# Layer norm statistics taken whole from VectorE's running sums in a two-layer encoder step

## The diff under test

The fp32 matmuls of the statistics go, except for half 1 of the last norm. VectorE adds chunks 6 and 7 of both halves to YS and QS; ScalarE and VectorE split the sums into high and low parts, for half 0 first x and then its squares, for half 1 both at once inside the loop over the chunks. TensorE works five of the eight tiles of chunk 6, half 1, before it sums half 0, and sums half 1 after the fifth chunk of `quad`. The low part of the third weight chunk behind a norm is formed by VectorE, right behind the head of half 0, instead of GpSimd.

```diff
@@ gpsimd
-            after_norm = [CBASE["win"] + 3, CBASE["cq"] + 3, CBASE["f2"] + 3]
+            after_norm = [CBASE[p] + e for p in ("win", "cq", "f2") for e in (2, 3)]
...
-                    if j in by_vector or j in after_norm or (l and j == CBASE["f1"] + 3):
+                    if j in by_vector or j in after_norm or (l and j - CBASE["f1"] in (2, 3)):
@@ tensor, quad
-                        if c == 3 and between is not None:
-                            between()
                         if c == 4:
                             pe.wait_ge(lo_ready[s], at_ + 1)
                             for k in range(4):
                                 low(3, 0, k)
                         if c >= 4:
                             one(3, 0, c)
+                        if c == 4 and between is not None:
+                            between()
@@ tensor, norm_sums(n, h)
-                pe.wait_ge(S["stats_ready"], 2 * n + 2 - h)
+                whole = h == 0 or n < 4 * L - 1
                 for i in (0, 1):
+                    pe.wait_ge(S["stats_ready"], 3 * n + (3 if h else i + 1))
                     out = PS[:, 4 + 2 * i + h, 0:TH]
                     mm(out, ONESR[:, :], SUMS_[:, (2 + i) * T + h * TH:(2 + i) * T + (h + 1) * TH], True, False)
-                    mm(out, ONESR[:, :], SUMS_[:, i * T + h * TH:i * T + (h + 1) * TH], False, False)
+                    m = mm(out, ONESR[:, :], SUMS_[:, i * T + h * TH:i * T + (h + 1) * TH], False, whole)
+                    if whole:
+                        m.then_inc(S["st_q"] if i else S["st_s"], 1)
@@ tensor, norm_last(l, i, h)
                 if h and 4 * l + i < 4 * L - 1:
-                    k = 2 * (4 * l + i)
-                    pe.wait_ge(S["pair_ok"], k + 1)
-                    mm(PS[:, 5, 0:TH], ONES, Y67[:, :], False, True).then_inc(S["st_s"], 1)
-                    pe.wait_ge(S["pair_ok"], k + 2)
-                    mm(PS[:, 7, 0:TH], ONES, SQ[0][:, hs(1)], False, True).then_inc(S["st_q"], 1)
+                    norm_sums(4 * l + i, 1)
                     return
@@ tensor, second_half and proj_end
-                norm_last(l, i, 0)
                 for p, (j, tiles) in enumerate(parts):
                     part(l, j, of(1, tiles), w_used[j % SLOTS])
-                    if p == 0:
+                    if p == 0 and 4 * l + i == 4 * L - 1:
                         norm_sums(4 * l + i, 1)
...
+                (j, tiles), rest = parts[0], parts[1:]
+                part(l, j, of(1, tiles[:5]))
                 norm_sums(n, 0)
-                second_half(l, n_of[name], parts)
+                second_half(l, n_of[name], [(j, tiles[5:])] + rest)
@@ scalar, layer_norm
                     square_last(j, 0, 1)
+                    sum_hi(n, 0)
+                    sum_hi(n, 1)
...
                         if not last and c == 3:
                             hi_to(c0 + 3)
+                        if not last and c == 4:
+                            sums_hi(n, 1)
                         if not last and c == 5:
                             means(1)
@@ scalar, proj_out
                         if m == KC - 3:
-                            sums_hi(4 * l + n, 1)
                             square_last(n, 0, 0)
-                            sums_hi(4 * l + n, 0)
@@ vector, layer_norm
+                def chunk_low(e):
+                    l_, j_ = (l, j1 + e) if j1 < CHUNKS else (l + 1, e)
+                    s, n_ = chunk_at(l_, j_)
+                    ve.wait_ge(hi_ready[s], n_ + 1)
+                    settle(ve)
+                    tt(WL[s][:, :], WR[s][:, :], WH[s][:, :].bitcast(F32), ALU.subtract).then_inc(lo_ready[s], 1)
+
+                def sum_lo(i_):
+                    ve.wait_ge(S["sums_hi"], 3 * n + i_ + 1)
+                    settle(ve)
+                    tt(SUMS_[:, i_ * T:i_ * T + TH], LN_[:, i_ * T:i_ * T + TH],
+                       SUMS_[:, (2 + i_) * T:(2 + i_) * T + TH].bitcast(F32), ALU.subtract).then_inc(S["stats_ready"], 1)
+
                 residual_last(0, 0)
                 ve.drain()
-                tt(YS[:, hs(0)], YS[:, hs(0)], Yf[:, ch(m6, 0)], ALU.add)
+                tt(YS[:, hs(0)], YS[:, hs(0)], Yf[:, ch(6, 0)], ALU.add)
                 ve.wait_ge(S["sq_last"], split(l, i, 0, 0))
                 settle(ve)
-                tt(QS[:, hs(0)], QS[:, hs(0)], SQ[m6 % 2][:, hs(0)], ALU.add)
+                tt(QS[:, hs(0)], QS[:, hs(0)], SQ[0][:, hs(0)], ALU.add)
+                residual_last(0, 1)
+                ve.drain()
+                tt(YS[:, hs(0)], YS[:, hs(0)], Yf[:, ch(7, 0)], ALU.add)
                 ve.drain().then_inc(S["sums_ok"], 1)
-                ve.wait_ge(S["sums_hi"], 2 * n + 1)
+                ve.wait_ge(S["sq_last"], split(l, i, 0, 1))
                 settle(ve)
-                sums_lo(1)
-                ve.wait_ge(S["sums_hi"], 2 * n + 2)
-                settle(ve)
-                sums_lo(0)
-                residual_last(0, 1)
+                tt(QS[:, hs(0)], QS[:, hs(0)], SQ[1][:, hs(0)], ALU.add)
+                ve.drain().then_inc(S["sums_ok"], 2 if last else 1)
+                sum_lo(0)
+                sum_lo(1)
                 head(0)
+                if not last:
+                    chunk_low(2)
...
                     if g == 2:
                         residual_last(1, 0)
+                        ve.drain()
+                        tt(YS[:, hs(1)], YS[:, hs(1)], Yf[:, ch(6, 1)], ALU.add)
                     if g == 3:
                         residual_last(1, 1)
                         ve.drain()
-                        tt(Y67[:, :], Yf[:, ch(6, 1)], Yf[:, ch(7, 1)], ALU.add).then_inc(S["pair_ok"], 1)
+                        tt(YS[:, hs(1)], YS[:, hs(1)], Yf[:, ch(7, 1)], ALU.add)
                     if g == 4:
                         ve.wait_ge(S["sq_last"], split(l, i, 1, 1))
                         settle(ve)
-                        tt(SQ[0][:, hs(1)], SQ[0][:, hs(1)], SQ[1][:, hs(1)], ALU.add).then_inc(S["pair_ok"], 1)
+                        tt(QS[:, hs(1)], QS[:, hs(1)], SQ[0][:, hs(1)], ALU.add)
+                        ve.drain()
+                        tt(QS[:, hs(1)], QS[:, hs(1)], SQ[1][:, hs(1)], ALU.add)
+                        ve.drain().then_inc(S["sums_ok"], 1)
+                    if g == 5:
+                        ve.wait_ge(S["sums_hi"], 3 * n + 3)
+                        settle(ve)
+                        sums_lo(1)
                     if g == 5 and not last:
...
+                        chunk_low(3)
```

More of the change, by code:

```diff
@@ L166, in build @@
         XH = place("XH", KC * T + PAD, F32R)
-        XL0 = at[0]
         XL = place("XL", KC * T + PAD, F32R)
-        Y67 = nc.alloc_sbuf_tensor_at("Y67", [128, TH], F32, offset=XL0 + (7 * T + TH) * 4)
         Yf = place("Y", KC * T)
@@ L326, in build @@
         names = ("const_in small_in x_in0 x_in1 x_in2 x_in3 x_hi x_ready mem_in mem_hi mem_ready "
-                 "group_end h_ready ff_sum ff_hi ff_lo ff_mm ff_part ff_copy y_upd y_sq q_add sums_ok sums_hi stats_ready half_mm y_last sq_last pair_ok st_s st_q st_rd moments var rstd ln_d y_fin "
+                 "group_end h_ready ff_sum ff_hi ff_lo ff_mm ff_part ff_copy y_upd y_sq q_add sums_ok sums_hi stats_ready half_mm y_last sq_last st_s st_q st_rd moments var rstd ln_d y_fin "
                  "caches_in gla_in pooled pool_mm pool_hi pool_lo kr_ready krp_ok krot_mm "
@@ L615, in norm_sums @@
             def norm_sums(n, h):
-                pe.wait_ge(S["stats_ready"], 2 * n + 2 - h)
+                whole = h == 0 or n < 4 * L - 1
                 for i in (0, 1):
+                    pe.wait_ge(S["stats_ready"], 3 * n + (3 if h else i + 1))
                     out = PS[:, 4 + 2 * i + h, 0:TH]
                     mm(out, ONESR[:, :], SUMS_[:, (2 + i) * T + h * TH:(2 + i) * T + (h + 1) * TH], True, False)
-                    mm(out, ONESR[:, :], SUMS_[:, i * T + h * TH:i * T + (h + 1) * TH], False, False)
+                    m = mm(out, ONESR[:, :], SUMS_[:, i * T + h * TH:i * T + (h + 1) * TH], False, whole)
+                    if whole:
+                        m.then_inc(S["st_q"] if i else S["st_s"], 1)
             def norm_last(l, i, h):
                 if h and 4 * l + i < 4 * L - 1:
-                    k = 2 * (4 * l + i)
-                    pe.wait_ge(S["pair_ok"], k + 1)
-                    mm(PS[:, 5, 0:TH], ONES, Y67[:, :], False, True).then_inc(S["st_s"], 1)
-                    pe.wait_ge(S["pair_ok"], k + 2)
-                    mm(PS[:, 7, 0:TH], ONES, SQ[0][:, hs(1)], False, True).then_inc(S["st_q"], 1)
+                    norm_sums(4 * l + i, 1)
                     return
-                direct = list(enumerate(SPLIT[i]))[1 - h:]
+                direct = list(enumerate(SPLIT[i]))
                 for g, m in direct:
@@ L1382, in square_last, with sum_hi @@
                     f(SQ[m % 2][:, hs(h)], Yf[:, ch(m, h)], ACT.Square).then_inc(S["sq_last"], 1)
+                def sum_hi(n, i):
```

(45 more changed lines are left out.)

## The program it belongs to

```python
def trunk_layer(x, ...):
    g, b = lw['ln_g'], lw['ln_b']
    x = layer_norm(ALPHA * x + 0.5 * swiglu(x, lw['w_ffn1_in'], lw['w_ffn1_out']), g[0], b[0])
    mix, ... = token_mixing(x, ...)
    x = layer_norm(ALPHA * x + mix, g[1], b[1])
    x = layer_norm(ALPHA * x + memory_attend(x, mem_k, mem_v, lw['mem_w_q'], lw['mem_w_o']), g[2], b[2])
    x = layer_norm(ALPHA * x + 0.5 * swiglu(x, lw['w_ffn2_in'], lw['w_ffn2_out']), g[3], b[3])
```

## Where the time went without the edit

| what | value |
|---|---|
| median of 3 runs | 2755.16 us (2754.96 to 2755.76) |
| profiled execution, its own time | 2756.9 us |
| its span in the trace | 2755.1 us |
| TensorE matmul busy | 2727.7 us, 99% |
| VectorE busy | 1799.2 us, 65% |
| ScalarE busy | 1172.5 us, 43% |
| GpSimd busy | 523.5 us, 19% |
| granted clock of TensorE | 0.999 of full speed |
| matmul's longest wait for a low part of x | 7.6 us, once, in all 7.6 us |

### Profiler output for the unedited kernel

One profiled execution on the slowest core, in us unless ns is written; L12 is line 12 of the kernel. 1 busy time (PEld: TensorE's weight loads), 2 busy tenths in 40 slices (PEclk: granted clock), 3 DMA queues, 4 the chain that ended last, 5 costly groups with the idle time before them and its releaser, 6 DMA issues.

```text
span 2755.1 us, 53787 instructions
## 1 busy us (share of the span) xinstructions
PE 2727.7 (99%) x21630; PEld 2637.4 (96%) x21630; DVE 1799.2 (65%) x2824; ACT 1172.5 (43%) x1840; POOL 523.5 (19%) x220
## 2 busy tenths in 40 slices
PE   8999999999999999999999999999999999999998
PEld 8999998799999899999999999987999998999998
DVE  6777666655446478777687776566554364777775
ACT  4344454522345363433454434544223453634344
POOL 0000023134372220000300001331443622100002
PEclk9999999999999999999999999999999999999999
DMA  4333322022362123233233333221233621233232
GB/s 156 103 97 93 100 82 93 24 93 92 94 214 77 44 83 98 89 102 94 88 93 97 95 96 96 82 85 40 85 94 93 214 70 51 83 98 92 93 100 71
DMA packets 75771, 257.94 MB, mean 94 GB/s; under 512 B 10704, under 2 KB 15696, under 8 KB 74256
## 3 DMA queue, kind: packets, MB, share of 16 engines
q1 hardware_dynamic: 68432, 240.66, 28.2%
q10 hardware_dynamic: 7104, 13.94, 1.4%
HBM read 246.70 MB, written 7.87 MB: 92 GB/s over the span
## 4 chain that ended last, share of the span: by engine, by line
PE 94%; DVE 3%; DVEq 1%; issue 1%; ACT 1%; ACTq 0%; DMA 0%; POOL 0%; PEldq 0%
PE PS L490 93%; DVE LNT L1766 1%; PE PS L895 0%; DVE SUMS L1766 0%; DVE O L1769 0%; PE PS L1193 0%; DVE SC L2278 0%; DVEq L2498 0%; DVEq L2290 0%; ACT LNT L1255 0%; DVE P L2298 0%; DVE Y L1769 0%; DMA WR<-in_w 0%; ACTq L1563 0%; DVEq L2087 0%
## 5 line engine op out<-in xcount | busy, mean ns | idle before, releaser
L480 POOL TENSOR_TENSOR WL<-WR,WH 128x1024 fp32r<-128x1024 f32 x216 | 523.3, 2436 | 2192.1 <-ACT WH L1255 2191.8
L490 PE MATMUL PS<-XH,WH 128*128 128x272 f32 x2464 | 596.7, 292 | 7.6 <-DVE XL L1766 7.6
L490 PE MATMUL PS<-XL,WH 128*128 128x272 f32 x2464 | 588.5, 289 | 0.0
L1255 ACT ACTIVATE WH<-WR 128x1024 fp32r<-128x1024 f32 x450 | 464.1, 1051 | 192.7 <-DMA WR<-in_w 161.9
L490 PEld LDWEIGHTS PS<-XH,WH 128*128 128x128 f32 x2464 | 425.8, 189 | 13.0 <-issue 9.6
L490 PEld LDWEIGHTS PS<-XL,WH 128*128 128x128 f32 x2464 | 426.7, 189 | 0.7 <-issue 0.5
L490 PE MATMUL PS<-XH,WL 128*128 128x272 f32 x2464 | 427.1, 289 | 0.2 <-DVE WL L1766 0.2
L1255 ACT ACTIVATE LNT<-PS 128x272 f32<-128x272 f32 (+5 forms) x350 | 153.6, 449 | 576.7 <-PE PS L490 560.9
L490 PEld LDWEIGHTS PS<-XH,WL 128*128 128x128 f32 x2464 | 354.6, 188 | 0.7 <-DVE WL L1766 0.4
L490 PE MATMUL PS<-HH,WH 128*128 128x272 f32 x1408 | 298.5, 289 | 0.0
L490 PE MATMUL PS<-HL,WH 128*128 128x272 f32 x1408 | 297.4, 288 | 0.0
(11 more groups left out here) (273 smaller groups left out, 5015.2 us busy)
## 6 DMA issues: line engine op xcount, KB each, us to landing
WR<-in_w SPq DMA_DIRECT2D x450, 512.0 KB, 3.7
MRAW<-in_mem ACTq DMA_DIRECT2D x2, 1024.0 KB, 4.9
MKs<-in_memk_in ACTq DMA_DIRECT2D x2, 1024.0 KB, 6.2
MVs<-in_memv_in ACTq DMA_DIRECT2D x2, 1024.0 KB, 9.4
out_mem_k<-MKp ACTq DMA_DIRECT2D x2, 1024.0 KB, 6.1
out_mem_v<-MVp ACTq DMA_DIRECT2D x2, 1024.0 KB, 8.6
out_y<-Y SPq DMA_DIRECT2D x3, 544.0 KB, 3.0
Y<-in_x ACTq DMA_DIRECT2D x2, 544.0 KB, 6.8
```

Source lines behind the costliest of these rows:

```text
L480: pool.tensor_tensor(WL[s][:, :], WR[s][:, :], WH[s][:, :].bitcast(F32), ALU.subtract).then_inc(lo_ready[s], 1)
L490: return pe.matmul(out, lhsT, rhs, start=start, stop=stop, skip_group_check=True)
L1255: return act.activation(out, in_, func, **kw)
```

## A guess before measuring

TensorE was taken to bound the kernel almost everywhere, with VectorE as close at a norm. A 4.8 us longer VectorE chain, less slack, gave 4.6 us, about 32 us over seven norms, plus under 1 us: 2786 us, range 2771 to 2795.

## On the chip

The kernel now needs 1.4% more time.

The changed kernel took 2792.9 us (median of 4 runs, 2792.48 to 2794.94), the kernel before 2755.46 us in the same comparison: a ratio of 1.0137, with a 95% interval of 1.0124 to 1.015. It is 37.4 us slower. The profiled execution took 2792.59 us, its span is 2790.8 us. TensorE's granted clock was 0.999 of full speed in both profiled executions.

The account below looks back on a forecast made before the run.

Parts of the forecast that it names:

- seven times 4.6 us: In seven norms, TensorE begins the seventh chunk some 4.6 us later: 4.8 us more VectorE chain, less the slack.
- TensorE's saving: On TensorE, 30 fp32 sums of 0.46 us go: 13.8 us saved if nothing waited.
- The slack at the seventh chunk: In the first norm, VectorE finishes the seventh chunk's low part about 0.2 us before TensorE begins that chunk.
- Half 0's whole sums: After chunk 7's update, two more additions and two splits start VectorE's head of half 0 1.4 us later.
- The third weight chunk adds 1.0 us: Its low part on VectorE adds 1.22 us ahead of the first chunk, less 0.2 us of present idling.
- Two additions and a split in the loop: In VectorE's chunk loop, additions of 0.44 us with drains add 1.0 us, and a split adds 0.72 us.
- The second head: VectorE's head for half 1 waits for TensorE's sums after the fourth chunk's low part: 0 to 1 us, taken as 0.7.
- The second half gives nothing back: In each norm's second half TensorE is the limit again, so none of the delay is recovered.
- The last norm is worth under 1 us: The eighth norm, outside the seven counted at 4.6 us each, adds under 1 us.

## Looking back

### Why the prediction was right

The prediction said that the kernel would be slower by some 31 us (2786 us, 2771 to 2795), since VectorE's chain through a norm leaves TensorE only 0.2 us of slack. The kernel took 2792.9 us, 37.4 us more than before. Direction, mechanism and range held. The number was 7 us short; the terms as written, seven times 4.6 us and up to 1 us for the last norm, give 2788 us, and 5 us are missing from these.

**The main cause.** In seven of the eight norms, the time from a projection's last update of half 0 to the seventh normalized chunk is set by one chain on VectorE, and the change lengthened it by 5.0 to 5.7 us (17.47 to 22.48 us in the first norm). TensorE therefore begins the seventh chunk 4.9 to 5.2 us later in each, 34.6 of the 37.4 us. TensorE's recorded waits for the low part of x went from 7.6 to 39.6 us, and the 13.8 us of fp32 matmuls that it was relieved of went into waiting too: in the first norm its six stops cost 7.3 us between the starts around them, against 0.5 us before, and four fp32 sums fewer give 1.8 us back, 4.9 us net. What shows the cause is not the trace alone: with half 1's statistics put back the kernel lost 21.1 of the 37.4 us, with half 0's put back 13.1, with the third weight chunk back on GpSimd 4.4. Together that is 38.5 us, so the three parts add up to within 1 us, and the first two gave time back although each returned fp32 matmuls to TensorE.

Point by point. "Head" is the first operation of VectorE on the summed statistics of a half.

- *TensorE's saving is worth nothing here.* In the changed kernel it held, as the parts put back show. In the kernel before, leaving out half 1's two fp32 sums in seven norms (6.4 us of TensorE) brought 2.5 us, so there a part of it counted.
- *The slack at the seventh chunk is 0.2 us.* This is so in the first norm, where it was read. In the other six VectorE was 0.5 to 0.6 us ahead of TensorE, because it idled 0.36 us less behind the second head. So in six norms 0.3 to 0.4 us more of the chain's lengthening was absorbed than the prediction took off; one norm had been taken for all.
- *Half 0's whole sums put the head 1.4 us later.* It was 1.48 us (2.05 to 3.53 us behind the update). Two additions, ScalarE's rounding of the sums and two splits now follow one another with a step from engine to engine each time: VectorE's rows show 0.23 us before the second addition and 0.23 us before the first split in which it waits.
- *The third weight chunk adds 1.0 us.* It was 1.10 us in the changed kernel. Moved alone in the kernel before, it cost 6.0 us over seven norms, by a wait of TensorE at the fourth chunk, where VectorE had been 0.4 us ahead. Undone in the changed kernel it returned only 4.4 us, because GpSimd's subtraction then lay across one of the new additions and stretched it from 0.44 to 1.07 us or more. So the move to VectorE is more than half paid for by what it spares: it costs 1.1 us behind the head and saves 0.65 us ahead of it.
- *Two additions and a split in the loop add 1.7 us.* It was 1.72 us (8.57 to 10.29 us between the first and the sixth low part of x).
- *The second head, that of half 1, waits 0 to 1 us for its sums, taken as 0.7.* This is the term that was most short. TensorE summed half 1 at 394.74 us, behind the fourth weight chunk's low products, for which it had to wait until VectorE had formed that low part. The head then waited 1.16 us and stood 1.07 us later than before. With the same sums moved ahead of those products the kernel was 7.6 us faster, 1.1 us per norm. The prediction had seen the wait and taken 0.4 us too little, 2.7 us in all.
- *The second half gives nothing back.* It held: from the head of half 0 in one norm to that in the next the changed kernel is 4.9 to 5.3 us longer (from 379.58 and 378.81 us in the first norm to 2771.21 and 2735.27 in the last, where the operation behind the head starts: 35.2 us in seven steps).
- *The last norm is worth under 1 us.* Its head is 1.5 us later too, and 0.3 us come back behind it.

These terms make 36.4 of the 37.4 us. The rest is not tied to the norms: the profiled execution before reached the first norm's update 0.7 us later than the changed one, ahead of all of this, and the two kernels' medians differ by 1.7 us more than the two profiled executions do (2792.59 and 2756.9 us).

The page alone would mislead here: VectorE is busy for 65% of the span and TensorE for 99%, which suggests work to be moved from the second to the first. The averages hide that in the 17.5 us from the update to the seventh low part VectorE's rows show only 0.8 us of idle time beside the 1.6 us for which it waits for the head's sums.

### What to carry to other kernels

Before work moves from the busy engine to the idle one, read the stretch in which it will run: lay the two engines' timelines side by side, and at every point where the one takes over from the other note by how much the faster is ahead. The smallest of these is the budget, and it is read in more than one repetition of the stretch. Here the runs met two such points: 0.2 us at the seventh chunk of one norm and 0.4 us at the fourth chunk of the others, for 3 to 5 us of new work. Where such a chain crosses engines, look also at where in the slower engine's order the answer is formed: moving four matmuls ahead of seven others was worth 7.6 us in seven norms, while 13.8 us of removed matmuls were worth nothing.

### What the runs showed of the hardware

- A VectorE addition of two operands in SBUF waits for a GpSimd subtraction that is under way. With the third weight chunk back on GpSimd, the addition begun at 376.15 us ended at 377.23, 0.30 us behind GpSimd's end at 376.93; it took 1.08 us in place of 0.44. The Trainium skill, in "SBUF — State Buffer", section "Who interferes with whom", says that a VectorE instruction with two SBUF inputs contends with a GpSimd instruction that reads SBUF, and that the order of issue decides which of the two blocks. By that rule, this case's trace agrees: seven of seven such additions were stretched, by 0.63 to 1.0 us, each ended 0.29 or 0.30 us behind GpSimd's end, and none was stretched in the changed kernel, where no GpSimd work lay across them. The kernel before shows the other side: its head of half 0 reads one operand from PSUM, it ran inside a GpSimd subtraction in each of seven norms (in the first at 378.29 us), and it took 0.44 us as in the eighth, where no GpSimd work was under way.

```profile
376.47 2.38 POOL L480 TENSOR_TENSOR WL<-WR,WH 128x1024 fp32r<-128x1024 f32 x1 [5.01 <-ACT WH L1255]
```

- A wait costs TensorE more than the idle time in its row. In the changed kernel the last matmul before the third chunk starts at 386.73 us and the next at 387.72, and its follower at 387.95. Unbroken, starts are 0.125 us apart, so 0.97 us are lost where the row says 0.70. Of the 0.27 us, 0.16 are in the records: the row counts from the end of a record of 0.29 us, although the next matmul could have started after 0.125. The other 0.1 is the follower's late start. In the first norm the four waits for x and the one for the weight chunk cost 0.23 to 0.27 us each in this way and the wait for the sums 0.4, some 1.7 us that the sum of the waits does not contain.
